# Split products for the wide score matmuls of two token mixers, and early tiles taken one step sooner

**Profile.** The page is one execution under the profiler, slowest core; times in us unless marked ns, Lnnn a source line. Parts: engine busy times, 40 slices in busy tenths (PEclk is TensorE's granted clock), DMA queues, the critical chain, the costliest instruction groups (busy, mean ns, idle before and its releaser), DMA issues.

```text
span 1847.5 us, 35631 instructions
## 1 busy us (share of the span) xinstructions
PE 1837.0 (99%) x13860; PEld 1745.6 (94%) x13860; DVE 1148.7 (62%) x1372; ACT 891.9 (48%) x1172; POOL 68.3 (4%) x92
## 2 busy tenths in 40 slices
PE   9999999999999999999999999999999999999998
PEld 9999999999999999999999889999999999988886
DVE  5766566656665576555555558666667667755555
ACT  6554445444544445444434446555555555544443
POOL 1820000000000000000000000000000000000000
PEclk9999999999999999999999999999999999999999
DMA  7575665666656655665666755666666666665554
GB/s 258 171 204 174 195 180 173 183 186 180 182 172 191 181 177 173 191 194 193 186 198 196 261 187 157 194 190 196 192 194 193 190 195 186 199 217 193 193 192 142
DMA packets 164369, 351.44 MB, mean 190 GB/s; under 512 B 10920, under 2 KB 11456, under 8 KB 163648
## 3 DMA queue, kind: packets, MB, share of 16 engines
q1 hardware_dynamic: 162640, 344.11, 60.6%
q10 hardware_dynamic: 1280, 5.08, 0.7%
q0 software_dynamic: 368, 1.09, 0.3%
HBM read 348.12 MB, written 2.12 MB: 190 GB/s over the span
## 4 chain that ended last, share of the span: by engine, by line
PE 97%; DVE 1%; DMA 1%; issue 1%; ACT 0%; POOL 0%; DVEq 0%; POOLq 0%; ACTq 0%
PE ps L1467 26%; PE ps L1468 26%; PE ps L1469 26%; PE ps L1740 11%; PE ps L1744 6%; PE ps L1700 1%; DMA raw<-in_w_in 0%; PE ps L1548 0%; PE ps L1676 0%; DMA raw<-in_w_out 0%; ACT w_hi L634 0%; PE ps L1557 0%; DVE w_lo L1005 0%; PE ps L1677 0%; PE ps L1505 0%
## 5 line engine op out<-in xcount | busy, mean ns | idle before, releaser
L1005 DVE TENSOR_TENSOR w_lo<-raw,w_hi 128x1024 fp32r<-128x1024 f32 x637 | 777.9, 1228 | 611.4 <-ACT w_hi L634 610.6
L634 ACT ACTIVATE w_hi<-raw 128x1024 fp32r<-128x1024 f32 (+1 forms) x641 | 674.9, 1059 | 739.8 <-PE ps L1469 580.2
L1467 PE MATMUL ps<-h,w_hi 128*128 128x256 f32 x3180 | 880.3, 277 | 1.0 <-DVE h L1001 0.9
L1469 PE MATMUL ps<-h,w_lo 128*128 128x256 f32 x3180 | 878.8, 276 | 0.0
L1468 PE MATMUL ps<-h,w_hi 128*128 128x256 f32 x3180 | 878.8, 276 | 0.0
L1467 PEld LDWEIGHTS ps<-h,w_hi 128*128 128x128 f32 x3180 | 597.1, 188 | 1.7 <-DVE w_lo L1005 1.1
L1468 PEld LDWEIGHTS ps<-h,w_hi 128*128 128x128 f32 x3180 | 597.1, 188 | 0.3
L1469 PEld LDWEIGHTS ps<-h,w_lo 128*128 128x128 f32 x3180 | 597.1, 188 | 0.0
L1740 PE MATMUL ps<-w_hi,ks_hi 128*128 128x512 f32 x448 | 174.5, 389 | 0.0
L1744 PE MATMUL ps<-w_lo,ks_hi 128*128 128x512 f32 x448 | 174.4, 389 | 0.0
L1740 PE MATMUL ps<-w_hi,ks_lo 128*128 128x512 f32 x448 | 138.1, 389 | 0.0
(11 more groups left out here) (204 smaller groups left out, 1486.9 us busy)
## 6 DMA issues: line engine op xcount, KB each, us to landing
raw<-in_w_in SPq DMA_DIRECT2D x287, 512.0 KB, 3.7
raw<-in_w_up SPq DMA_DIRECT2D x176, 512.0 KB, 4.4
raw<-in_w_down SPq DMA_DIRECT2D x88, 512.0 KB, 4.6
raw<-in_w_branch_m SPq DMA_DIRECT2D x32, 512.0 KB, 4.5
raw<-in_w_branch_a SPq DMA_DIRECT2D x32, 512.0 KB, 4.5
raw<-in_w_out SPq DMA_DIRECT2D x32, 512.0 KB, 4.7
x<-in_x ACTq DMA_DIRECT2D x1, 2048.0 KB, 12.2
gm<-in_channel_rows SPq DMA_DIRECT2D x3, 512.0 KB, 7.4
```

The lines of the kernel that those rows point to most:

```text
L634: return nc.scalar.activation(out_ap, in_ap, ACT.Copy, scale=scale)
L1005: nc.vector.tensor_tensor(w_lo[:, at:at + UNIT], raw[:, slot, :], w_hi[:, at:at + UNIT].bitcast(F32), ALU.subtract).then_inc(lo_done, 1)
L1467: nc.tensor.matmul(out_ap, stat_hi, mov_hi, start=start, stop=False, skip_group_check=True)
L1469: return nc.tensor.matmul(out_ap, stat_lo, mov_hi, start=False, stop=stop, skip_group_check=True)
```

**Timings so far.**

| what | value |
|---|---|
| time, median of 3 runs | 1849.39 us (1849.22 to 1849.85) |
| profiled execution: its time / its span | 1849.28 / 1847.5 us |
| granted TensorE clock over the span | 0.999 |
| TensorE busy | 1837.0 us, 99% |
| VectorE / ScalarE busy | 62% / 48% |
| chain that ended last | TensorE 97% |
| all waits of TensorE listed | 1.2 + 0.9 + 0.8 + 0.3 us |
| split of a unit, ScalarE L634 / VectorE L1005, mean | 1.059 / 1.228 us |
| fp32r product of 256 columns, start to start (276.01 back to 275.21, seven products) | 0.80 / 7 us |
| first fp32r product after fp32 work, start to next start (276.58 to 276.78) | 0.20 us |
| four Exp of one head with their accumulator reads (L783), first start to the start of what follows (260.73 to 262.48) | 1.75 us |
| VectorE from reciprocal to combined maps of a head (L1191 to L1001), 270.16 to 271.90 | 1.74 us |

**Task.**

```python
h = rmsnorm(x, g_pre_mix)
proj = h @ w_in                      # one wide projection, cut into the parts below
m_qk = silu(causal_dwconv(m_qk))     # branch A: mLSTM, 8 heads of 256
s_qk = einsum('bhtd,bhsd->bhts', m_q, m_k) * w_ts
num  = einsum('bhts,bhsv->bhtv', s_qk, m_v)
s    = einsum('bqhcd,bshcd->bhcqs', a_q, a_k) * scale   # branch B: two maps per head, 128 deep
p    = softmax(s - slope * dist)     # block-causal mask
attn = p[:, :, 0] - lam * p[:, :, 1]
ha   = einsum('bhqs,bshd->bqhd', attn, a_v)
# branch projections, gated merge, output projection, residual; then a gated FFN with its own conv
```

**Change tried.** In the first turn the early tiles 8 to 15 are copied (and their rests formed) at `u` 1 to 4 instead of 2 to 5, and ahead of that step's weight split. The 256-column score products become `three` on split operands, for which ScalarE makes four copies per turn (512, 1024, 1024 and 512 columns) and VectorE four subtractions. The halves lie in places of `hm`, `ha` and the new tile `m_k0`. The 128-column score products stay fp32. The attention scores and the softmax steps behind them move one `u` later.

```diff
@@ ScalarE, mix_turn (the first hunk is the same on VectorE)
+                    if first and 1 <= u < 5:
+                        early_tile(2 * u + 6)
+                        early_tile(2 * u + 7)
                     if u or not first:
                         split_ahead(g, U_MIX, BASE_MIX, u, home_mix)
-                    if first and 2 <= u < 6:
-                        early_tile(2 * u + 4)
-                        early_tile(2 * u + 5)
...
+                    if u in (12, 16):
+                        scalar.wait_ge(read_qk, g * 2 + (1 if u == 12 else 2))
+                        copy(lam[:, 3:4], (qT if u == 12 else kT)[:, 0, 0:1])
+                        if u == 12:
+                            ins = copy(hm_hi[:, ds(g * 4, 4), 0:P], qT[:, :, P:T])
+                        else:
+                            ins = copy(ha_hi[:, ds(g * 4, 4), :], kT[:])
+                        ins.then_inc(qk_hi, 1)
                     if u in (23, 47):
                         scalar.wait_ge(pe_done, g * U_MIX + units_done(u))
...
-                    if u in (20, 22):
-                        j = (u - 20) // 2
+                    if u in (21, 23):
+                        j = (u - 21) // 2
                         scalar.wait_ge(a_max, g * 2 + (j + 1))
...
+                    if u == 36:
+                        scalar.wait_ge(qk_ready, g * 2 + 1)
+                        copy(lam[:, 3:4], qT[:, 0, 0:1])
+                        copy(hm_hi[:, ds(g * 4, 4), :], qT[:]).then_inc(mq_hi, 1)
+                    if u == 44:
+                        scalar.wait_ge(qk_ready, g * 2 + 2)
+                        copy(m_k0[:, 0, :, :], kT[:, :, 0:P]).then_inc(mk_hi, 1)
@@ VectorE, mix_turn
+                    if u in (13, 16):
+                        vec.wait_ge(qk_hi, g * 2 + (1 if u == 13 else 2))
...
+                        ins.then_inc(qk_lo, 1)
+                    if u == 37:
+                        vec.wait_ge(mq_hi, g + 1)
+                        nc.vector.tensor_tensor(hm_lo[:, ds(g * 4, 4), :], qT[:], hm_hi[:, ds(g * 4, 4), :].bitcast(F32),
+                                                ALU.subtract).then_inc(m_lo, 1)
+                    if u == 45:
+                        vec.wait_ge(mk_hi, g + 1)
+                        nc.vector.tensor_tensor(m_k0[:, 1, :, :], kT[:, :, 0:P], m_k0[:, 0, :, :].bitcast(F32),
+                                                ALU.subtract).then_inc(m_lo, 1)
-                    if u in (18, 20):
-                        j = (u - 18) // 2
+                    if u in (19, 21):
+                        j = (u - 19) // 2
                         vec.wait_ge(a_score, g * 2 + (j + 1))
...
-                    if u in (21, 23):
-                        j = (u - 21) // 2
+                    if u in (22, 24):
+                        j = (u - 22) // 2
                         vec.wait_ge(a_exp, g * 2 + (j + 1))
@@ TensorE
-                    if u == 17:
-                        pe.wait_ge(read_qk, g * 2 + 2)
+                    if u == 18:
+                        pe.wait_ge(qk_lo, g * 2 + 2)
...
-                                nc.tensor.matmul(ps[:, bank, P:P + T], q[:, P:T], k[:, 0:T], start=True, stop=True)
+                                three(ps[:, bank, P:P + T], hm_hi[:, t, 0:P], hm_lo[:, t, 0:P], ha_hi[:, t, :], ha_lo[:, t, :],
+                                      start=True, stop=True)
                                 last = nc.tensor.matmul(ps[:, bank, 0:P], q[:, 0:P], k[:, 0:P], start=True, stop=True)
...
                     if u == 46:
                         pe.wait_ge(qk_ready, g * 2 + 2)
+                        pe.wait_ge(m_lo, g * 2 + 2)
                         pe.wait_ge(a_done, g + 1)
                         for j in range(2):
-                            for s in range(2):
-                                for dt in range(2):
-                                    last = nc.tensor.matmul(ps[:, 4 + j, (0, 256)[s]:(256, 384)[s]],
-                                                            kT[:, 2 * j + dt, s * P:(s + 1) * P], qT[:, 2 * j + dt, s * P:T],
-                                                            start=dt == 0, stop=dt == 1)
+                            for dt in range(2):
+                                t = 2 * j + dt
+                                three(ps[:, 4 + j, 0:T], m_k0[:, 0, t, :], m_k0[:, 1, t, :], hm_hi[:, 4 * g + t, :],
+                                      hm_lo[:, 4 * g + t, :], start=dt == 0, stop=dt == 1)
+                            for dt in range(2):
+                                last = nc.tensor.matmul(ps[:, 4 + j, T:T + P], kT[:, 2 * j + dt, P:T], qT[:, 2 * j + dt, P:T],
+                                                        start=dt == 0, stop=dt == 1)
                         last.then_inc(m_score, 1)
```

More of the change, by code:

```diff
@@ L222, in build_layer @@
             at_lo = sb("at_lo", [P, AT_ALL], F32R, stack=under_on)
+        with ExitStack() as under_on:
+            m_k0 = sb("m_k0", [P, 2, 4, P], F32R, stack=under_on)
         on = sb("on", [P, TB, 2, HD], stack=heads)
@@ L304, in build_layer @@
         qk_ready = sem("qk_ready")
+        qk_hi = sem("qk_hi")
+        qk_lo = sem("qk_lo")
+        mq_hi = sem("mq_hi")
+        mk_hi = sem("mk_hi")
+        m_lo = sem("m_lo")
         v_lo_done = sem("v_lo_done")
@@ L1177, in mix_turn @@
                         by_token(kT[:], 1, g * U_MIX + units_done(u), read_qk)
-                    if u in (18, 20):
-                        j = (u - 18) // 2
+                    if u in (13, 16):
+                        vec.wait_ge(qk_hi, g * 2 + (1 if u == 13 else 2))
+                        if u == 13:
+                            ins = nc.vector.tensor_tensor(hm_lo[:, ds(g * 4, 4), 0:P], qT[:, :, P:T],
+                                                          hm_hi[:, ds(g * 4, 4), 0:P].bitcast(F32), ALU.subtract)
+                        else:
+                            ins = nc.vector.tensor_tensor(ha_lo[:, ds(g * 4, 4), :], kT[:],
+                                                          ha_hi[:, ds(g * 4, 4), :].bitcast(F32), ALU.subtract)
+                        ins.then_inc(qk_lo, 1)
[9 more added lines that the diff above has]
+                        j = (u - 19) // 2
                         vec.wait_ge(a_score, g * 2 + (j + 1))
@@ L1674, in _ @@
                                 q, k = qT[:, 2 * j + m, :], kT[:, 2 * j + m, :]
+                                t = 4 * g + 2 * j + m
                                 bank = 4 + 2 * j + m
-                                nc.tensor.matmul(ps[:, bank, P:P + T], q[:, P:T], k[:, 0:T], start=True, stop=True)
+                                three(ps[:, bank, P:P + T], hm_hi[:, t, 0:P], hm_lo[:, t, 0:P], ha_hi[:, t, :], ha_lo[:, t, :],
+                                      start=True, stop=True)
                                 last = nc.tensor.matmul(ps[:, bank, 0:P], q[:, 0:P], k[:, 0:P], start=True, stop=True)
```

**Predicted.** The prediction took TensorE, busy for 99% of the span, to bound the kernel. It summed 1849.4 - 1.7 (savings) + 6.5 (softmax wait) + 3 (k's wait) = 1857 us, range 1852.0 to 1860.0.

**Effect.** Change in run time: +0.75%.

The kernel with the change takes 1863.19 us (median; 1862.0 to 1863.77) against 1849.31 us before: a ratio of 1.0075, 95% interval 1.0057 to 1.0092. It is 13.9 us slower. The profiled execution took 1862.8 us with a span of 1861.0 us at a granted clock of 0.999, so the clock has no part in it.

What follows compares the result with a forecast made beforehand.

Steps and rivals of the forecast that it cites:

- Attention softmax: At u 23 on ScalarE, Exp behind the v copies makes TensorE wait about 1.5 us per turn, 6.5 us in all.
- The wait for k's rest: At u 44, ScalarE stands until k is ready; TensorE then waits about 0.8 us per turn, 3 us in all.
- The other engines have room for the copies elsewhere: Outside the two forecast waits, the new copies fit on the other engines; no cost was given.
- The savings: On TensorE, faster fp32r products and the lost wait of the first turn save together about 1.7 us.
- The first turn's wait: TensorE's 0.86 us wait in the first turn should go, since tile 8 is copied while ScalarE was idle.
- The change of type: On TensorE, the first fp32r product after fp32 work loses about 0.09 us, leaving about nothing saved in the attention scores.

**Why the prediction had the direction and one chain right, and the size wrong.**

The measured outcome is 13.9 us slower (1849.31 to 1863.19 us). The main cause is three new waits of TensorE (two in every turn, the third in three of the four), 14.1 us by the trace. They are made by new or moved steps that stand, in the program order of ScalarE and VectorE, ahead of work that TensorE soon needs: putting one Exp ahead of the v copies took 6.75 us off, leaving out the four steps for q and k of the mLSTM scores took 8.4 us off, and both together gave 1847.84 us against 1849.2 us before. For the Exp the runs show that the place alone makes the wait. For the steps of q and k they show that these steps make the waits; whether another place would have avoided them was not run.

- **Attention softmax: right.** The prediction said that the second head's Exp, moved one `u` later, falls behind the v copies, which wait for unit 23, and that the next split and its rest on VectorE then stand ahead of the maps: 1.5 us per turn, 2.5 in the first, 6.5 us in all (its own terms add up to 7.0). The trace has 1.4 us three times and 2.1 us in the first turn, 6.3 us. With the two steps exchanged on ScalarE 0.2 us was left.
- **The wait for k's rest: the chain was right, its start was not.** The prediction added the chain from k to its rest to the time at which k was ready before, and got 0.8 us per turn, 3 us in all (four times its 0.8 is 3.2). The trace has 4.8 us. With q's steps left out and only k's kept, the wait was 0.7 us per turn at most and 2.2 us in all. The chain was sized well; k itself came later, because of q.
- **"The other engines have room for the copies elsewhere": this step failed.** The prediction put every other new copy and subtraction at nothing and gave no row for it; what stood ahead of it were shares of busy time (VectorE 62%, now 63%). VectorE had room on average, but not between units 37 and 45. There ScalarE stood 1.47 us for q and copied it for 1.05 us ahead of a unit's split, for which VectorE then idled 1.03 us, and q's subtraction took another 1.22 us. The taking of k's bank moved from 0.2 to 2.0 us after unit 39. The convolution of k, which VectorE works off in order with the splits, then made the rest of unit 45 late by 1.0 us in three of four turns. With q's steps alone these three waits (2.9 us) came back and the kernel took 3.5 us more than without q's and k's steps. With k's steps alone the taking of k's bank was on time and no unit was late. In all, q's copy and subtraction put 3.0 us of one wait and 2.6 us of the other on the path, none of it forecast. How the delay divides between the two is read from one turn's trace, and neither was run alone.
- **The cost of a stop was left out.** A listed wait is shorter than the time lost. Unit 46's last product would have handed over at 341.84, and the next started at 343.20: 1.36 us, listed as 1.20, since the list counts from that product's end at 342.00. What follows a wait also takes 0.05 to 0.11 us longer to its successor. By an estimate from the starts of these stops, eleven of them add about 2.3 us; it was not measured by itself.
- **The savings were sized too small.** The prediction gave 1.7 us. The first turn's wait won 1.1 us (unit 4 starts at 20.01 instead of 21.13), and the products 0.53 us per turn, 2.1 us in all. Most of the error lies in the attention scores, where it took 0.09 us off for each change from fp32 to fp32r and left nothing. The first fp32r product after fp32 work does take 0.20 us to its successor, but it starts early: the fp32 product of 128 columns ahead of it takes 0.14 us to the next start there, and 0.22 us ahead of another fp32 product. The change of type costs nearly nothing, and a block goes from 0.65 to 0.58 us. With all copies and waits kept and the products fp32 again the kernel was slower still, 1866.89 us, though by more than these rows explain.

The sum by the trace: 14.1 + 2.3 - 1.1 - 2.1 = 13.2 us, against 13.5 us between the two spans (1847.5 and 1861.0) and 13.9 us between the medians. Of the prediction's terms, the unforecast q steps miss 5.6 us and the stops 2.3 us; the savings, forecast 1.5 us too small, hide a part of that.

The Trainium skill (FP8 and Floating Point Precision, TensorE Precision Notes) says that a true fp32 product takes four passes through the array. The trace agrees nearly: 0.43 us for 256 columns in fp32 is 3.7 times the 0.115 us of one fp32r product of that width. By these two times, three fp32r products (0.345 us) save a fifth of an fp32 product.

**What to carry to other kernels.**

When TensorE is 99% busy, a copy on another engine is free only if nothing that TensorE wants soon stands behind it: follow each new step down its engine's program order to the next result TensorE waits for, in every stretch, and don't read room from a share of busy time. Count the time that a step stands waiting for its own data, too: here ScalarE's 1.47 us of standing for q held up a split just as the work did. A step moved by one place can fall behind a wait that it didn't have before, and the order within that place decides. The faster products bring 0.53 us per turn, and each new wait here cost 1.0 to 2.1 us.

**What was not expected of the hardware.**

- The start-to-start time of the first fp32r product after fp32 work (0.20 us against 0.115 us) is not a cost by itself: the fp32 product ahead of it hands over 0.08 us sooner (0.14 against 0.22 us). A gap has to be read together with the one ahead of it.
- A wait for a semaphore of VectorE can be listed as "issue": in the turn that was read, the subtraction for k ended at 343.10 and TensorE started at 343.20, with 1.20 us idle and no releaser named. Without the steps for q and k the wait was gone.
